# Filler matmuls taken out, and the end of the mLSTM stage reordered, in a two-model transformer kernel

### What does this kernel compute?

```python
def _rmsnorm(x, g):
    xf = x.astype(jnp.float32)
    y = xf * lax.rsqrt(jnp.mean(xf * xf, axis=-1, keepdims=True) + RMS_EPS)
    return (y * g.astype(jnp.float32)).astype(x.dtype)
...
def _ab_mixer(hn, w_in, if_bias, mlstm_norm, conv_w, conv_b, w_r, b_r, w_i, b_i, lam, w_out):
    ...
    h_a = _mlstm(q.astype(f32).reshape(hs), k.astype(f32).reshape(hs), v.astype(f32).reshape(hs),
                 gi.astype(f32) + ifb[:A_HEADS], gf.astype(f32) + ifb[A_HEADS:])
    h_a = jax.nn.sigmoid(o.astype(f32)).reshape(hs) * h_a
    h_a = h_a * lax.rsqrt(jnp.mean(h_a * h_a, axis=-1, keepdims=True) + EPS)
    h_a = (h_a * mlstm_norm.astype(f32).reshape(A_HEADS, A_HEAD_DIM)).reshape(bsz, t_all, A_WIDTH)
    h_b = _rg_lru_branch(xb, gate, conv_w, conv_b, w_r, b_r, w_i, b_i, lam)
    y = jnp.concatenate([h_a, h_b], axis=-1).astype(hn.dtype)
    return y @ w_out
...
    h = _rmsnorm_2(h, norm_final)
    return h[:, N_META:, :]
```

### Which lines change?

All filler matmuls are taken out: `keep_busy` and its calls in `norm_sum`, in the convolution and ahead of the feed-forward, and the filler between two sums of `norm_sum`. In the tail of the mLSTM stage the last head's steps are put in another order on three engines: TensorE turns v and mixes before the output parts that stood ahead of them; ScalarE makes the last head's output gate at the end of the head loop, with the switch back to the exponential tables ahead of the weights split; VectorE finishes the head before the last first, then splits, then makes the shifts.

```diff
         @block.tensor
-            def keep_busy(n, bank=7):
-
-                for _ in range(n):
-                    nc.tensor.matmul(PS[:, bank, 0:S1], mean, rope_cos[:, 0:S1], start=True, stop=True)
...
             def norm_sum(k, n):
 
                 first = DC * (k // 2)
-                keep_busy(3 if k == 0 else 5)
                 for c in range(DC):
                     pe.wait_ge(squares_ready, first + c + 1)
                     nc.tensor.matmul(PS[:, 4, 0:n], mean, sq[:, c % 4, 0:n], start=(c == 0), stop=(c == DC - 1))\
                         .then_inc(square_summed, 1)
-                    if c < DC - 1:
-                        nc.tensor.matmul(PS[:, 7, 0:P], mean, rope_cos[:, 0:P], start=True, stop=True)
-                keep_busy(6)
...
                 last.then_inc(C["mean_ready"], 1)
-                keep_busy(8, 5)
                 pe.wait_ge(C["squares_ready"], 1)
                 for c in range(DC):
                     last = nc.tensor.matmul(PS[:, 7, 0:S1], mean, conv_sq[:, c, :], start=(c == 0), stop=(c == DC - 1))
                 last.then_inc(C["var_ready"], 1)
-                keep_busy(11, 5)
...
                 scores(last_head)
+                turn_v(last_head)
                 pe.wait_ge(out_evacuated, evacuated(phase))
                 part_output(0, 0, 0)
-                turn_v(last_head)
+                mix(last_head)
                 part_output(1, 0, 1)
-                mix(last_head)
                 part_output(2, 1, 0)
...
                 post_sum(4 * layer + 1, S1, ph[f"ffn_in{layer}"].before)
-                keep_busy(7, 6)
                 src, ready = normed(2 * layer + 1, S1)
...
         (ScalarE, mlstm)
-                        if n == 7 and i + 1 < A_HEADS:
+                        if n == 7:
                             output_gate(i)
                 after, hd = phase.after, A_HEADS - 1
+                exp_tables()
                 split(after, 0, 1)
                 weights(hd)
                 values(hd)
-                output_gate(hd)
-                exp_tables()
                 split_part(after, 0, 2, 0)
...
         (VectorE, mlstm)
                 after, hd = phase.after, A_HEADS - 1
+                take(hd - 1)
+                split(after, 0, 1)
                 shifts(hd)
-                split(after, 0, 1)
                 weights(hd)
-                take(hd - 1)
                 split_part(after, 0, 2, 0)
```

### Where does the old version spend its time?

One profiled execution on the slowest core, in us unless ns is written; L12 is line 12 of the kernel. 1 busy time (PEld: TensorE's weight loads), 2 busy tenths in 40 slices (PEclk: granted clock), 3 DMA queues, 4 the chain that ended last, 5 costly groups with the idle time before them and its releaser, 6 DMA issues.

```text
span 2559.6 us, 54456 instructions
## 1 busy us (share of the span) xinstructions
PE 2481.1 (97%) x19017; PEld 2364.8 (92%) x19017; DVE 1733.0 (68%) x3437; ACT 1349.0 (53%) x2835; POOL 10.2 (0%) x17
## 2 busy tenths in 40 slices
PE   8999999999999999999999999999999999988998
PEld 7899998989999999899998999999888999777998
DVE  6557666977656776776666477666656775777765
ACT  4556556556554444365555556556644444554443
POOL 0000000000000000000000000000000000000000
PEclk9999999999999999999999999999999999998999
DMA  6535563325643434346645446644434555332553
GB/s 206 177 123 174 181 203 115 99 87 170 203 157 118 129 121 125 107 150 187 198 139 190 139 149 189 204 166 139 130 119 133 171 173 172 114 100 91 172 173 130
DMA packets 103386, 385.48 MB, mean 151 GB/s; under 512 B 11344, under 2 KB 13392, under 8 KB 103024
## 3 DMA queue, kind: packets, MB, share of 16 engines
q1 hardware_dynamic: 102784, 381.90, 47.2%
q0 software_dynamic: 496, 2.24, 0.2%
HBM read 383.05 MB, written 1.05 MB: 150 GB/s over the span
## 4 chain that ended last, share of the span: by engine, by line
PE 86%; DVE 8%; ACT 3%; issue 2%; DMA 0%; ACTq 0%; DVEq 0%; SPq 0%
PE acc L494 24%; PE acc L496 24%; PE acc L495 24%; PE acc L677 2%; DVE weights_lo L1731 2%; PE acc L661 1%; PE acc L662 1%; PE acc L663 1%; PE acc L758 1%; ACT weights_hi L1104 1%; PE acc L717 1%; PE acc L602 1%; PE acc L538 1%; PE acc L738 1%; DVE xn L1775 1%
## 5 line engine op out<-in xcount | busy, mean ns | idle before, releaser
L1731 DVE TENSOR_TENSOR weights_lo<-weights,weights_hi 128x512 fp32r<-128x512 f32 (+1 forms) x1392 | 905.6, 683 | 447.2 <-ACT weights_hi L1104 441.6
L494 PE MATMUL acc<-xn_parts,weights_hi 128*128 128x256 f32 (+1 forms) x3456 | 993.3, 287 | 25.4 <-DVE weights_lo L1731 6.5
L496 PE MATMUL acc<-xn_parts,weights_lo 128*128 128x256 f32 (+1 forms) x3456 | 974.2, 282 | 0.0
L495 PE MATMUL acc<-xn_parts,weights_hi 128*128 128x256 f32 (+1 forms) x3456 | 974.2, 282 | 0.0
L1104 ACT ACTIVATE weights_hi<-weights 128x512 fp32r<-128x512 f32 (+1 forms) x1392 | 811.8, 620 | 238.1 <-PE acc L496 208.0
L494 PEld LDWEIGHTS acc<-xn_parts,weights_hi 128*128 128x128 f32 x3456 | 651.5, 189 | 48.6 <-issue 29.2
L496 PEld LDWEIGHTS acc<-xn_parts,weights_lo 128*128 128x128 f32 x3456 | 654.0, 189 | 0.0
L495 PEld LDWEIGHTS acc<-xn_parts,weights_hi 128*128 128x128 f32 x3456 | 652.0, 189 | 1.2
L494 PE MATMUL acc<-arena_r,weights_hi 128*128 128x256 f32 (+1 forms) x1792 | 511.3, 285 | 4.1 <-DVE weights_lo L1731 2.8
L496 PE MATMUL acc<-arena_r,weights_lo 128*128 128x256 f32 (+1 forms) x1792 | 506.9, 283 | 0.0
L495 PE MATMUL acc<-arena_r,weights_hi 128*128 128x256 f32 (+1 forms) x1792 | 506.9, 283 | 0.0
(11 more groups left out here) (290 smaller groups left out, 2509.8 us busy)
## 6 DMA issues: line engine op xcount, KB each, us to landing
weights<-in_ffn_in SPq DMA_DIRECT2D x176, 512.0 KB, 3.7
weights<-in_ffn_out SPq DMA_DIRECT2D x64, 704.0 KB, 4.1
weights<-in_att_in SPq DMA_DIRECT2D x72, 512.0 KB, 3.5
weights<-in_mlp_in SPq DMA_DIRECT2D x64, 512.0 KB, 3.5
weights<-in_mlp_out SPq DMA_DIRECT2D x64, 512.0 KB, 3.5
weights<-in_ret_qk SPq DMA_DIRECT2D x32, 512.0 KB, 3.8
weights<-in_ret_v SPq DMA_DIRECT2D x32, 512.0 KB, 4.1
weights<-in_ret_g SPq DMA_DIRECT2D x32, 512.0 KB, 3.6
```

Of the source, the lines that this page charges most:

```text
L494: nc.tensor.matmul(acc, hi, src_hi, start=first, stop=False)
L495: nc.tensor.matmul(acc, hi, src_lo, start=False, stop=False)
L496: return nc.tensor.matmul(acc, lo, src_hi, start=False, stop=last)
L1731: nc.vector.tensor_tensor(w_lo[sub % phase.subs][:, 0:n, :], raw[slot][:, j * SUB:j * SUB + n, :], w_hi[sub % phase.subs][:, 0:n, :].bitca ...
```

### What were the times without the change?

| | before |
|---|---|
| time, median of 3 (us) | 2558.12 (2552.15 to 2561.38) |
| the profiled execution (us) | 2561.38, span 2559.6 |
| mean granted TensorE clock | 0.989 |
| PE busy | 2481.1 us (97%) |
| VectorE busy | 1733.0 us (68%) |
| ScalarE busy | 1349.0 us (53%) |
| chain that ended last | PE 86%, DVE 8%, ACT 3% |
| `keep_busy` matmuls (L488) | 100, two passes each |
| matmuls between the sums (L541) | 35, two passes each |

### Faster or slower?

New time over old: 1.0058, so slower.

| | before | after |
|---|---|---|
| time, median of 11 (us) | 2554.49 (2546.48 to 2561.38) | 2571.58 (2560.02 to 2574.50) |
| the profiled execution (us) | 2561.38, span 2559.6 | 2568.70, span 2566.9 |
| mean granted TensorE clock | 0.989 | 0.974 |
| PE busy | 2481.1 us | 2448.4 us |

The change makes the kernel slower: these medians differ by 17.1 us. Over all 20 runs of the kernel after, whose median is 2569.35 us, the ratio is 1.0058, with a 95% interval of 1.0043 to 1.0073, which is 14.9 us; so the cost is about 15 to 17 us.

The account below looks back on a forecast made before the run. The prediction took TensorE, busy in 97% of the span, to bound the kernel. Norm sums 12 us, feed-forward entries 8, convolution 4 and mLSTM tail 2 made +26 us: 2582 us, range 2565 to 2602.

Parts of the forecast that it names:

- Taking fillers out frees nothing: Where fillers stood, the path runs through ScalarE and VectorE, so removing them frees no time and leaves gaps.
- The clock falls in gaps of 2 to 3 us: Behind gaps left by the fillers TensorE's granted clock falls, to 0.50; four to five us of streaming there lose about 2 us.
- 2 us for each entry, 8 in all: Four entries to the feed-forward, where 3 us of filler go: 2 us lost at each, 8 us.
- Five norm sums at 2.4 us, 12 us: At five norm sums, longer partial sums and slow streaming for a while cost 2.4 us each, 12 us.
- The sums would become longer: In the norms, partial sums become longer than the VectorE beat that paces them; part of the 2.4 us each.
- the streaming behind them would be slow: Behind the norm sums, TensorE streams slowly for a while; part of the 2.4 us each.
- The convolution at 4 us: In the convolution, gaps of about 4 and 5 us make the second sum run at half clock, costing 4 us.
- The mLSTM tail at 2 us: In the mLSTM tail, mixing starts about 1 us later behind a gap of some 2.7 us; with the clock, 2 us.

Follow-up runs that it names:

- 20 runs: All timed runs of the kernel after the change, not a follow-up: median 2569.35 us, ratio 1.0058 against the kernel before.

### Why was the prediction right in sign and range, and wrong in three of its terms?

The change took out constant matmuls that kept TensorE occupied at the norms, at the feed-forward entries and in the convolution, and gave the mLSTM tail a new order. Forecast was +26 us, to 2582; measured was +17.1 us, to 2571.58 (14.9 us over all 20 runs). From the 2558.12 us that were given for the kernel before, 26 us more is 2584, so the forecast has a slip of 2 us in its base; its terms are judged below.

**Main cause.** TensorE's clock falls to 0.50 (1.2 GHz) behind gaps that the change opens, and it costs time where TensorE sets the pace. Two places make nearly all of it. With only the fillers at the feed-forward entries and in the convolution taken out, the kernel took 2559.89 us against 2551.70 (ratio 1.0031, interval 1.0018 to 1.0044). With only the tail reordered it took 2569.82 against 2564.80 (1.0024, 1.0007 to 1.0041), and with the gap in that tail filled by five constant matmuls 2564.15. The two ratios together make 1.0055, against 1.0058 for the change.

- **Taking fillers out frees nothing: right.** The first useful matmul behind them had to wait for other engines in any case; without them it waits longer and starts no earlier. The one exception is the first norm, where three fillers held up the sums: they start at 11.54 us instead of 12.86, and the work behind is 0.4 us earlier.
- **The clock falls in gaps of 2 to 3 us: right.** The granted clock was 0.50 behind waits of 2.38 us (mLSTM tail), 2.75 us (a norm) and 3.46 us (an entry). At a feed-forward entry the wait grew from 0.44 to 3.46 us, and the products behind it ran 11 in 2 us where they had run 20. The forecast of 2 us for each entry, 8 in all, was near: 6.7 us by the stretches of the two traces.
- **Five norm sums at 2.4 us, 12 us: wrong, and the largest error.** The clock does fall there, but with only the norm sums' fillers taken out the time was unchanged: 2551.16 against 2551.70 us, ratio 1.0001 (0.9992 to 1.0011). Two steps failed. The sums would become longer, it was said; at the norm 420 us into the run they took 5.90 us instead of 5.74, since the clock was at 0.50 for only part of them and VectorE and ScalarE hand over the squares at nearly that pace. And the streaming behind them would be slow; but the first products go at the rate at which VectorE finishes chunks (0.73 us for each, where three products at half clock take 0.64), and by the time TensorE has the work to itself the clock is back. This is not so at every norm: at the one 1310 us into the run VectorE's last chunk was done at 1314 us, the clock was at 0.50 until 1316, and that norm took 1.1 us more than before. At 420 us the kernel before lost its clock just behind, where the next layer had begun to stream, and without fillers the fall came earlier, in the place where it is free; but some executions with the fillers show no such fall, so this gain is not the change's alone.
- **The Trainium skill** ("TensorE: Matmul & The Clock Gate", section "Terms") prices throttled time at that time times (1 - K/N), with K/N the share of the clock that is granted: half of it here. The feed-forward entries agree in direction, with 11 products for 20; the norms do not, with windows at 0.50 and a ratio of 1.0001. The measurement decides: here the price was paid only for time in which TensorE was what the others wait for.
- **The convolution at 4 us: too much.** Its second sum took 5.41 us for 3.72, and that 1.7 us is all: the clock came back within the sum, and the products behind the next gap follow VectorE's splits (0.67 us a chunk, against 0.64 us for three products at half clock).
- **The mLSTM tail at 2 us: too little.** The cause was named rightly: the sigmoid and its two table loads (1.28 us each) stand ahead of the weights split, mixing starts about 1 us later (8.47 us behind the head's first matmul, 7.57 before), and a gap of 2.38 us opens (2.7 forecast). What was mis-sized is the clock: the whole mixing is TensorE's, it runs at 0.50, and takes 9.7 us instead of 5.4, and the output part behind it starts its products 0.23 us apart instead of 0.13. The stretch grew by 7.3 us. With five constant matmuls put in that gap it grew by 1.0 us, and the kernel took 2564.15 us against 2564.80; with the gate put back behind the values, the rest of the new order kept, it took 2563.97, and the stretch was 1.4 us shorter than before. So the early mixing is no loss, and 6.3 of 7.3 us are the clock.
- **The table loads by the Trainium skill** ("ScalarE: Activation LUTs", section "What ACT_TABLE_LOAD costs"): about 1283 ns for a load and some 1380 ns of drain. The trace agrees on the load, 1.28 us; the sigmoid starts 1.30 us after its load does, so no such drain shows here and the measured 1.28 us is what counts.
- **The errors offset each other.** 12 us too much at the norms, 2 too much in the convolution and 1 in the entries, 5 too little in the tail: that the total stayed within the range is partly luck.

**What stays open.** With all fillers taken out and the tail as before, the kernel took 2577.81 us against 2564.80 (1.0055, 1.0040 to 1.0071), more than its two halves measured alone (1.0031 and 1.0001). In the trace of that kernel the entries grew by 5.3 us and the convolution by 1.5, near the 4.8 and 1.4 with only those fillers out, and the norms didn't grow (-0.3); so the rest doesn't show at these places. Its profiled run was the shortest of only six, and the halves were timed on another chip; whether they add something to each other wasn't settled.

### What carries over to other kernels?

Before a filler matmul is called waste or a lost clock is priced, ask who sets the pace in the microseconds behind the gap: half clock cost 8 us in all where TensorE was the one to wait for (feed-forward entries, convolution) and nothing that could be measured at five norms, where VectorE paced most of the products. When steps are moved forward on one engine, follow the slowest input of the step on the others: a table load on ScalarE ahead of it made a gap of 2.38 us; the later start cost 1.0 us and the clock behind the gap 6.3 us. A gap that can't be closed can be filled: five matmuls into a free bank took the tail from +7.3 to +1.0 us.

### What was not expected of the hardware?

The same loops have two paces at the same granted clock. In the first feed-forward, before and after, windows of 20 us with TensorE busy throughout (columns as above):

```profile
262.00:282.00 20.00, 20.00 (x172) 20.00 (x172) 13.13 (x26) 9.91 (x21) 0.00 (x0) 1.00 0.66 186
```

```profile
262.00:282.00 20.00, 20.00 (x179) 20.00 (x179) 14.10 (x27) 11.82 (x24) 0.00 (x0) 1.00 0.60 186
```

From start to start a matmul of 256 columns takes 118 ns in the first and 113 ns in the second, steadily, and a long stage mostly keeps its pace (in the kernel before, slow from 239 to 362 us and fast from there to 416); which stages are slow differs from one execution to the next. Summed over each trace (start to start above 113.3 ns, in stretches of twelve matmuls with a mean between 116.5 and 119 ns) the slower pace costs 14.4 us in the profiled execution before and 8.2 us after, so 6.2 us of the change's cost don't show in the 7.3 us by which those two differ; without them it would be 13.5 us, near the 14.9 us of all runs. The kernels with the gap filled and with the gate put back show it most: their profiled spans are 2546.7 and 2563.5 us, with 2.9 and 22.4 us at the slower pace, and their medians are equal (2564.15 and 2563.97). What picks the pace was not found. For a change of half a per cent, one pair of profiles shows where the time went, and only repeated runs show how much.
